# TensorE sums each expert batch one segment later; the gather ring has eight slots after mixing, six during it

## What was changed

TensorE's part of a segment adds the batch of the segment before instead of its own; the last one that is due then is added behind the last output projection. VectorE, ScalarE and the order of GpSimd's gathers stay. From gather 232 (WIDER) on, the ring has two more slots, in memory that mixing used, so that from there four batches are in it instead of three; the first gather into them waits for a load that follows mixing.

```diff
-RING = 6
+RING, LATE_RING = 6, 8
...
-        dg = sb("dg", [P, RING, GT])
+        dg = sb("dg", [P, LATE_RING, GT])
...
-        dots, ge, wt = sb("dots", [P, RING]), sb("ge", [P, RING]), sb("wt", [P, RING])
+        dots, ge, wt = sb("dots", [P, LATE_RING]), sb("ge", [P, LATE_RING]), sb("wt", [P, LATE_RING])
...
-        sb("filler", [P, KD * DPROJ - (RING * 2 * DM + 7 * DM + RING * GT + 6 * NSLOT + 3 * RING + 8 * TK)])
...
+            more = sl("more", [P, LATE_RING - RING, 2 * DM])
...
         AHEAD = RING // BATCH
+        WIDER = BATCH * (B_MIXED + 8)
+        WIDE = tuple(range(RING, LATE_RING)) + tuple((WIDER + i) % RING for i in range(RING))
+        SLOT = lambda at: at % RING if at < WIDER else WIDE[(at - WIDER) % LATE_RING]
+        LANDED = lambda at: 16 * (at // RING + 1) if at < WIDER else 16 * (len(range(SLOT(at), WIDER, RING) if SLOT(at) < RING else ()) + (at - WIDER) // LATE_RING + 1)
+        FREED = lambda at: at + 1 if at < WIDER else at + 1 + RING - LATE_RING
+        slot = lambda at: ring[:, SLOT(at), :] if SLOT(at) < RING else more[:, SLOT(at) - RING, :]
...
@@ GpSimd, gathered(b)
-                        pool.wait_ge(sem("slot_free"), at + 1)
+                        pool.wait_ge(sem("slot_free"), FREED(at))
+                        if at == WIDER:
+                            pool.wait_ge(sem("xm_in"), 16 * LATE + 32)
                         pool.sem_inc(sem("pool_fence"), 1)
-                        pool.indirect_dma_start(ring[:, at % RING, :], None, a["uv"], bass.IndirectOffsetOnAxis(eidxs[n % 2][:, k:k + 1], 0)).then_inc(sem(f"landed{at % RING}"), 16)
+                        pool.indirect_dma_start(slot(at), None, a["uv"], bass.IndirectOffsetOnAxis(eidxs[n % 2][:, k:k + 1], 0)).then_inc(sem(f"landed{SLOT(at)}"), 16)
...
-                    if b + AHEAD < NBATCH:
-                        gathered(b + AHEAD)
+                    gathered(b + AHEAD)
...
-                for b in range(B_MIXED - 2, NBATCH):
-                    cp(b)
+                for b in range(B_MIXED - 2 + AHEAD, NBATCH):
+                    gathered(b)
...
@@ TensorE, peer(b)
-                            at, sl = ROWS_OF(n, k % GROUPS(n), c), (BEFORE(n) + k) % RING
+                            at, sl = ROWS_OF(n, k % GROUPS(n), c), BEFORE(n) + k
                             bk = SUM_BANK(n) + (c if n else 0)
-                            mm = pe.matmul(bank[bk][at, :], dg[:, sl, :], ring[:, sl, DM + 512 * c:DM + 512 * c + 512],
+                            mm = pe.matmul(bank[bk][at, :], dg[:, SLOT(sl), :], slot(sl)[:, DM + 512 * c:DM + 512 * c + 512],
...
@@ TensorE, cp(b)
-                    peer(b)
+                    if b:
+                        peer(b - 1)
...
@@ TensorE, behind the two halves of the last output projection
+                peer(B_MIXED - 1)
                 for b in range(B_MIXED, NBATCH):
...
@@ VectorE, dotted(b)
-                        dve.wait_ge(sem(f"landed{at % RING}"), (at // RING + 1) * 16)
-                        u = ring[:, at % RING, 0:DM]
-                        ins = dve.tensor_tensor_reduce(u, u, h2p[:, g, :], 1.0, 0.0, ALU.mult, ALU.add, dots[:, at % RING:at % RING + 1])
+                        dve.wait_ge(sem(f"landed{SLOT(at)}"), LANDED(at))
+                        u = slot(at)[:, 0:DM]
+                        ins = dve.tensor_tensor_reduce(u, u, h2p[:, g, :], 1.0, 0.0, ALU.mult, ALU.add, dots[:, SLOT(at):SLOT(at) + 1])
...
```

More of the change, by code:

```diff
@@ L1869, in peer @@
                     act.wait_ge(sem("dots"), b + 1)
-                    sl = (BEFORE(n) + ks[0]) % RING
+                    sl = SLOT(BEFORE(n) + ks[0])
                     own.mark(act.activation(ge[:, sl:sl + BATCH], dots[:, sl:sl + BATCH], ACT.Gelu_apprx_tanh))
@@ L1873, in peer @@
                     for k in ks:
-                        at = (BEFORE(n) + k) % RING
+                        at = SLOT(BEFORE(n) + k)
                         ins = act.activation(wt[:, at:at + 1], ge[:, at:at + 1], ACT.Copy, scale=gates[:, k:k + 1])
```

## The computation

```python
x = x + g1 * token_mixers(h)          # W_out(concat[SSD, FoX, ChunkMLP]), tile by tile along the sequence
x = x + g2 * peer(h2)
# peer, for each token n:
ue = u_tab[eidx]                      # 128 rows of 1024
ve = v_tab[eidx]
act = gelu(einsum('nhkd,nd->nhk', ue, hb))
out = einsum('nhk,nhkd->nd', g * act, ve)
```

## Baseline

| what | value |
|---|---|
| median of the runs | 4037.45 us |
| profiled execution: time, span | 4041.61 us, 4039.6 us |
| TensorE matmuls, busy | 2326.6 us (58%) |
| VectorE, busy | 2217.2 us (55%) |
| GpSimd, busy | 1345.0 us (33%) |
| ScalarE, busy | 1102.4 us (27%) |
| gathers (software queue) | 1140.92 MB, 72.6% of the DMA engines' span |
| one gather, issue to landing, median | 9.0 us |
| first and last sum of a batch on TensorE (L1629) start at | 600.8 and 4032.4 us |

### One profiled run, no edit

One profiled execution on the slowest core, in us unless ns is written; L12 is line 12 of the kernel. 1 busy time (PEld: TensorE's weight loads), 2 busy tenths in 40 slices (PEclk: granted clock), 3 DMA queues, 4 the chain that ended last, 5 costly groups with the idle time before them and its releaser, 6 DMA issues.

```text
span 4039.6 us, 34345 instructions
## 1 busy us (share of the span) xinstructions
PE 2326.6 (58%) x11119; PEld 970.9 (24%) x11119; DVE 2217.2 (55%) x5415; ACT 1102.4 (27%) x3443; POOL 1345.0 (33%) x1192
## 2 busy tenths in 40 slices
PE   6799956756756776446455455446545644644333
PEld 4477633523533443101110101011011110101000
DVE  1211315675965454348657647756764774675444
ACT  1221214224333332132322232232232223222222
POOL 0000012222222222244444444444444444444443
PEclk7799977767866666657566567556656755655555
DMA  8433147758767767899999999999999999999998
GB/s 304 146 111 128 56 167 297 284 205 298 286 243 262 256 221 246 346 383 375 369 391 391 386 397 402 381 392 404 390 392 384 400 395 390 388 389 383 385 391 340
DMA packets 231029, 1287.85 MB, mean 319 GB/s; under 512 B 39361, under 2 KB 48513, under 8 KB 90561
## 3 DMA queue, kind: packets, MB, share of 16 engines
q0 software_dynamic: 156672, 1140.92, 72.6%
q1 hardware_dynamic: 74176, 144.74, 10.4%
HBM read 1252.98 MB, written 32.59 MB: 318 GB/s over the span
## 4 chain that ended last, share of the span: by engine, by line
DMA 34%; PE 19%; DVE 13%; ACT 9%; issue 6%; POOL 5%; SPq 0%; POOLq 0%; ACTq 0%; DVEq 0%
DMA ring<-in_uv,eidx 32%; PE bank L1629 9%; DVE ring L2060 7%; POOL ring L1586 5%; ACT dg L1880 3%; ACT wt L1875 2%; PE bank L1709 2%; PE bank L1759 1%; PE bank L1692 1%; ACT ge L1871 1%; PE bank L1682 1%; ACT L1871 1%; DMA h2p<-h2d 1%; DMA xbc<-proj_x 1%; PE bank L1766 1%
## 5 line engine op out<-in xcount | busy, mean ns | idle before, releaser
L1586 POOL DMA_INDIRECT ring<-in_uv,eidx x1088 | 1289.5, 1185 | 2166.2 <-PE bank L1629 1895.8
L1629 PE MATMUL bank<-ring,dg 128*32 128x512 f32 x4352 | 932.6, 944 | 1607.8 <-ACT dg L1880 1600.5
L2060 DVE CUSTOM_DVE_ANT_0 ring<-ring,h2p 128x1024 f32<-128x1024 f32 x1088 | 1319.5, 1223 | 955.6 <-DMA ring<-in_uv,eidx 927.0
L1871 ACT ACTIVATE ge<-dots 128x2 f32<-128x2 f32 x544 | 110.5, 203 | 2007.5 <-DVE dots L2060 2007.1
L1629 PEld LDWEIGHTS bank<-ring,dg 128*32 128x32 f32 x4352 | 104.1, 131 | 2295.9 <-ACT dg L1880 2230.0
L1822 PE MATMUL bank<-wk,h2T 128*128 128x512 f32 x384 | 328.6, 960 | 0.0
L1880 ACT ACTIVATE dg<-four,wt 128x32 f32<-128x32 f32 x1088 | 290.0, 313 | 17.8
L1875 ACT ACTIVATE wt<-ge,gp 128x1 f32<-128x1 f32 x1088 | 261.0, 287 | 17.8
L1822 PEld LDWEIGHTS bank<-wk,h2T 128*128 128x128 f32 x384 | 86.0, 274 | 243.8 <-issue 243.8
L1709 PE MATMUL bank<-wout,pT 128*128 128x512 f32 x256 | 118.2, 616 | 0.0
L1170 POOL TENSOR_SCALAR rstd<-ssum 128x1 f32<-128x1 f32 x8 | 1.5, 192 | 303.0 <-ACT kh L1261 303.0
(11 more groups left out here) (498 smaller groups left out, 2714.1 us busy)
## 6 DMA issues: line engine op xcount, KB each, us to landing
wout<-in_w_ada SPq DMA_DIRECT2D x10, 2048.0 KB, 11.8
ring<-in_uv,eidx POOLq DMA_INDIRECT x1088, 9.0
kh<-wk_d SPq DMA_DIRECT2D x32, 512.0 KB, 6.7
win<-in_w_in SPq DMA_DIRECT2D x1, 10288.0 KB
wout<-in_w_out SPq DMA_DIRECT2D x2, 4096.0 KB, 21.1
wqp<-in_wqT SPq DMA_DIRECT2D x16, 512.0 KB, 4.2
wk_d<-wkp SPq DMA_DIRECT2D x16, 512.0 KB, 2.9
wk<-wk_d SPq DMA_DIRECT2D x16, 512.0 KB, 34.9
```

The lines of the kernel that those rows point to most:

```text
L1586: pool.indirect_dma_start(ring[:, at % RING, :], None, a["uv"], bass.IndirectOffsetOnAxis(eidxs[n % 2][:, k:k + 1], 0)).then_inc(sem(f"lan ...
L1629: mm = pe.matmul(bank[bk][at, :], dg[:, sl, :], ring[:, sl, DM + 512 * c:DM + 512 * c + 512], start=(k < GROUPS(n)), stop=(k >= SLOTS(n) - ...
L1871: own.mark(act.activation(ge[:, sl:sl + BATCH], dots[:, sl:sl + BATCH], ACT.Gelu_apprx_tanh))
L2060: ins = dve.tensor_tensor_reduce(u, u, h2p[:, g, :], 1.0, 0.0, ALU.mult, ALU.add, dots[:, at % RING:at % RING + 1])
```

## Forecast, written ahead of the run

It took TensorE's wait for diagonals to hold up mixing, and the nearly full DMA engines (0.98 busy) to bound the stage after. 4037 - 175 + 65 - 5 gave about 3922 us, stated as 3930, between 3860 and 4010.

## Measured

Change in run time: -7.5%.

The kernel takes 3739.36 us (median of 4 runs, 3732.92 to 3743.4) against 4040.06 us: ratio 0.9251, 95% interval 0.923 to 0.9273. That is 300.7 us less, where the prediction summed up 115 us.

The account below looks back on a forecast made before the run.

Parts of the forecast that it names:

- The step that failed: After mixing, at 388 GB/s with DMA engines 0.98 busy, two more slots close only part of the missing 0.02: 5 us.
- bound by the gathers: The stage after mixing is limited by its gathers (DMA engines 0.98 busy); mixing, at 0.74, is not.
- Mixing: At segment ends TensorE waits for diagonals, about 350 us without start-up; summing one segment later saves half, 175 us.
- the later release: In mixing, slots come free a segment later, so VectorE waits for rows and GpSimd's powers are delayed: 65 us charged together.
- VectorE's tile step: In mixing, TensorE arriving sooner often waits for this instead, so only half of about 350 us is credited.
- GpSimd's small powers: In mixing, these stand behind the later release in GpSimd's queue; part of the 65 us charged.
- The earlier start reaches the end whole: The stage after mixing starts earlier and keeps its length, so all of mixing's gain reaches the end.
- The way to the other side: Gather latency bounds mixing; VectorE waits about 2 us more per segment, 108 segments, than TensorE saves: about 4060 us; slower: 0.09.

## Looking back

### Why the prediction was wrong

The time came out 191 us under the forecast of 3930 us and below its range. The sum had been 3922 us, rounded up by 8. Of the rest, the stage behind mixing makes 152 us (157 measured, 5 in the sum) and mixing 30 us (140 measured, 110 in the sum).

**The step that failed** was the one on the stage of gathers behind mixing: "Two more slots can close only part of the missing 0.02 of 2330 us: 5 us." The two slots brought 157 us (3887.75 us with the slots alone, sum not delayed, against 4044.88 us of the kernel before beside it); by the traces of the kernels before and after, the stage became 152 us shorter (2397.1 to 2245.6 us). The prediction took the busy share of the DMA engines, 0.98, for a bound on what they move, and its first paragraph counted the stage as "bound by the gathers". The main cause of the missed time is that the stage was bound by the round of a slot: refill, 9.6 us of landing, dot, ScalarE's three steps, sum, release, in all 16.3 us for the three batches of a six-slot ring, 5.4 us each. With eight slots the round is 19.8 us for four batches, 4.95 us each, and the rate goes from 388 to 416 GB/s while the share goes from 0.98 to 1.00. Two runs show this from both sides. Eight buffers of which at most six were taken at once, with the late sum, took 3897.66 us, so it is the slots taken at once that count and not the buffers. Six slots with 0.75 us taken out of ScalarE's part of the round (Gelu and gate left out behind mixing) saved 127 us, which a saturated DMA could not have given back: with the same six slots the rate rose from 392 to 415 GB/s. The ring stops being the bound at seven slots: with at most seven taken the kernel took 3743.32 us, so the eighth added nothing clear of noise.

The page before held a hint: its best slice, 404 GB/s, stood above the 388 of the stretch. That the chain ran through VectorE, ScalarE, TensorE and GpSimd between two gathers was no proof, because with eight slots it still does. The Trainium skill says in "Perfetto Trace Analysis", section "Identifying the Most-Contended Engine", to judge DMA by the bytes moved against the peak, because occupancy misleads with 16 engines. The traces agree: between shares of 0.99 and 1.01 there lie 392 and 420 GB/s. The same page, section "Engine Utilization" under "Roofline", puts the aggregate of a single core's 16 engines at about 435 GB/s; the highest slice of the kernel after is 424 GB/s, which fits. Before the change that figure would have put the stage at 388 / 435 = 0.89 of the peak, an estimate from that page.

**Mixing: right in kind, near in size, and the size in part by luck.** The prediction had TensorE stand still for the diagonals of its own segment's batch, credited half of about 350 us (175) and charged 65 for the later release, net 110 us. With the late sum alone the kernel took 3904.66 us, 140 us less. The 350 us were read from a stretch that reached over both ends of mixing; inside it these waits were 288.8 us. They fell to 100.7 us, 188 less, and as the prediction said, TensorE then waited more for VectorE's tile step and for ScalarE's exps: its other waits rose by 113 us. That leaves 75 us of idle time saved, costs of the later release included. Another 68 us of the 143 by which mixing became shorter came from a term that the prediction does not have: the same matmuls of mixing took 588.6 instead of 656.9 us, at a granted clock of 0.76 instead of 0.71. This went with the late sum in every kernel: with it the granted clock of mixing was 0.76 or 0.77, without it 0.70 or 0.71. No run separates the clock from the waits, so how it came about stays open.

The later release alone, put into the kernel with early sums, cost 15 us, where 65 were charged; at the faster pace it was not measured apart. There VectorE's waits for gathered rows rose from 23.1 to 88.5 us over mixing, so the cost may be larger. The claim that GpSimd's small powers would be held up is borne out, by about 20 and 15 us of waits of VectorE for them.

**The earlier start reaches the end whole: nearly right.** With the late sum alone mixing ended 154 us earlier and the span 136 us: the stage behind was 2415.4 us long against 2397.1. With eight slots almost all arrived: the late sum moved the end of mixing by 148.6 us (1644.7 to 1496.1) and the end of the span by 143.5 (3885.2 to 3741.7). One batch more lay behind mixing, about 5 us; the other 13 us with six slots are open. The savings of the halves add up: 140 + 157 = 297 us against 301 together.

**The way to the other side** (gather latency becomes the bound of mixing, VectorE waits about 2 us more in each of 108 segments than TensorE saves, 4060 us) did not come about. VectorE's added waits for rows in mixing are 65 us, less than the 188 that TensorE saved on the diagonals. Its price did not fit its condition either: 2 us in each of 108 segments are 216 us, and 4060 us is only 23 above the 4037 us before.

### What to carry to other kernels

A ring of buffers can go no faster than its slots divided by the time of one round, whatever the busy share of the DMA engines says. Walk the chain of waits from one refill to the next to get that time. That the chain closes through compute engines does not prove that the ring binds: it did so with six slots, where the ring bound, and with eight, where it no longer did. The test is to add a slot or to shorten the round. While the ring binds, both raise the bytes per second (here 392 to 418 and 392 to 415 GB/s); once the transfers bind, the landing time grows and the bytes per second stand still. Here seven slots were enough and the eighth brought only queueing. Where an in-order engine waits at the end of each step for others to prepare its side work, taking that work one step later removes most of that wait (here 188 of 289 us), but part of it comes back as other waits (113 us), and buffers come free later. Compare the busy time of the same work too: it can change with the granted clock.

### What the runs showed of the hardware

- The busy share of the DMA engines does not tell how full they are near the top: 392 GB/s at 0.99 (before, 2000 to 3500 us), 415 GB/s at 1.01 (six slots, shorter round), 420 GB/s at 1.01 (eight slots). On average a packet of the gather queue lasted longer in the kernel with fewer gathers under way: these packets took 72.6% of 16 x 4039.6 us before and 74.8% of 16 x 3741.7 us after, for the same 156672 packets: 0.300 and 0.286 us each.
- The step from six to seven slots taken at once gave nearly all (392 to 418 GB/s, landing 9.1 to 10.1 us); from seven to eight the rate rose by 2 GB/s and the landing time by 2.4 us.
- With six slots the rate rose from 392 to 415 GB/s at an unchanged landing time of about 9 us, with ScalarE's part of the round shorter.
- TensorE's granted clock over mixing was 0.71 with each batch summed in its own segment and 0.76 with the sums one segment later; the same matmuls were busy for 656.9 and 588.6 us.
